# 192 unused 64x64 TensorE products ahead of the first LayerNorm's transposes

**Profiler page.** How to read it: one execution, slowest core, us unless ns; L and a number is a source line. 1 busy time by engine, 2 the same in 40 slices (tenths; PEclk the granted TensorE clock), 3 DMA queues, 4 the chain that set the end, 5 groups by cost and what they waited for, 6 DMA issues and landing times.

```text
span 1640.7 us, 24955 instructions
## 1 busy us (share of the span) xinstructions
PE 1509.3 (92%) x9966; PEld 1021.2 (62%) x9971; DVE 601.6 (37%) x1333; ACT 388.0 (24%) x813; POOL 108.7 (7%) x127
## 2 busy tenths in 40 slices
PE   6998999998896999999889999999978959999998
PEld 3554777775664777775768788878866444333333
DVE  2233322223233322222336755676564061111113
ACT  2222312222222322222223223422331011111112
POOL 2000000000000000000121122211210010000001
PEclk9999999999998999999789999999998979999999
DMA  8333444441532344441522202220120257999970
GB/s 242 103 105 114 153 154 153 153 153 56 155 97 77 129 154 153 153 153 36 169 77 79 79 3 77 78 79 31 75 103 2 103 231 321 403 420 420 420 298 26
DMA packets 149225, 245.60 MB, mean 150 GB/s; under 512 B 17082, under 2 KB 124258, under 8 KB 136850
## 3 DMA queue, kind: packets, MB, share of 16 engines
q1 hardware_dynamic: 147696, 241.75, 42.3%
q0 software_dynamic: 752, 2.29, 0.5%
q10 hardware_dynamic: 690, 0.28, 0.1%
HBM read 243.23 MB, written 1.08 MB: 149 GB/s over the span
## 4 chain that ended last, share of the span: by engine, by line
PE 86%; DVE 6%; ACT 4%; issue 2%; DMA 1%; POOL 1%; ACTq 0%; SPq 0%; DVEq 0%; POOLq 0%
PE wb L891 19%; PE acc L910 9%; PE wb L1007 7%; PE wb L1263 7%; PE wb L789 5%; PE wb L1012 4%; PE acc L867 4%; PE wb L1300 3%; PE acc L1286 3%; PE acc L1208 3%; PE acc L1108 2%; PE acc L1113 2%; PE acc L1100 2%; PE acc L1378 2%; PE wb L792 1%
## 5 line engine op out<-in xcount | busy, mean ns | idle before, releaser
L891 PE MATMUL wb<-hT,W 128*128 128x256 f32 x1408 | 308.0, 379 | 0.6 <-DVE hT L1791 0.6
L891 PEld LDWEIGHTS wb<-hT,W 128*128 128x128 f32 x1408 | 267.4, 190 | 45.1 <-issue 9.6
L910 PE MATMUL acc<-W,work 128*128 128x512 f32 x352 | 154.8, 593 | 2.1 <-DVE work L1879 2.1
L1007 PE MATMUL wb<-hT,W 128*128 128x256 f32 x512 | 122.5, 393 | 0.0
L910 PEld LDWEIGHTS acc<-W,work 128*128 128x128 f32 x352 | 66.7, 190 | 78.4 <-issue 77.4
L1263 PE MATMUL wb<-W,work 128*64 128x512 f32 x512 | 112.7, 592 | 0.0
L1007 PEld LDWEIGHTS wb<-hT,W 128*128 128x128 f32 x512 | 97.5, 196 | 14.1
L1480 ACT ACTIVATE work<-work,cols 128x256 f32<-128x256 f32 x88 | 48.0, 592 | 218.3 <-DVE work L1859 218.2
L1859 DVE TENSOR_TENSOR work<-wb,work 128x512 f32<-128x512 f32 x44 | 30.4, 692 | 166.1 <-PE wb L891 155.9
L789 PE MATMUL wb<-W,hT 128*128 128x384 f32 x256 | 89.8, 501 | 0.8 <-DMA W<-in_w_qkv_a_dram 0.8
L1263 PEld LDWEIGHTS wb<-W,work 128*64 128x64 f32 x512 | 37.1, 137 | 72.0 <-issue 71.9
(11 more groups left out here) (340 smaller groups left out, 1973.9 us busy)
## 6 DMA issues: line engine op xcount, KB each, us to landing
W<-in_experts_gate_up_dram SPq DMA_DIRECT2D x64, 1024.0 KB, 11.6
W<-in_w_up_dram SPq DMA_DIRECT2D x44, 1024.0 KB, 7.6
W<-in_w_down_dram SPq DMA_DIRECT2D x22, 1024.0 KB, 5.0
W<-in_gdn_w_in_dram SPq DMA_DIRECT2D x16, 1024.0 KB, 9.4
wide<-in_experts_down_dram SPq DMA_DIRECT2D x16, 1024.0 KB, 12.2
work<-in_experts_down_dram SPq DMA_DIRECT2D x16, 1024.0 KB, 12.5
W<-in_w_qkv_a_dram SPq DMA_DIRECT2D x24, 512.0 KB, 6.5
W<-in_gdn_w_in_dram SPq DMA_DIRECT2D x16, 512.0 KB, 5.3
```

Source lines behind the costliest of these rows:

```text
L891: ins = pe.matmul(wb[:, bank, half * T:(half + 1) * T], w[:, kt, f * P:(f + 1) * P], hT[:, kt, :], start=kt == 0, stop=kt == KT - 1)
L910: ins = pe.matmul(all_acc[2 * t + n], aT[:, s, f, t * P:(t + 1) * P], w_down(s)[:, f, n * 512:(n + 1) * 512], start=False, stop=False, ski ...
L1007: ins = pe.matmul(wb[:, tile // 2, tile % 2 * T:(tile % 2 + 1) * T], w[:, k, tile % 2 * P:(tile % 2 + 1) * P], hT[:, k, :], start=k == 0, ...
```

**Old kernel.**

| | value |
|---|---|
| median of 3 runs | 1641.55 us |
| lowest, highest | 1640.46, 1641.93 us |
| profiled execution: time, span | 1642.48 us, 1640.7 us |
| mean granted TensorE clock | 0.967 |
| TensorE matmul busy | 1509.3 us (92%), 9966 instructions |
| VectorE busy | 601.6 us (37%) |
| ScalarE busy | 388.0 us (24%) |

**Reference program.**

```python
h = _gdn_mixer(x, ...)                                  # projections, delta rule, product with w_out
x = _layernorm(DEEPNORM_ALPHA * x + h, ln_g[i, 0], ln_b[i, 0])
h = _hier_moe(x, ...)                                   # router logits, top group, top-2 experts, experts
x = _layernorm(DEEPNORM_ALPHA * x + h, ln_g[i, 1], ln_b[i, 1])
x = x + jax.nn.sigmoid(x @ pe_w_gate[i]) * (p[i] @ pe_w_proj[i])
```

**Patch.** Between the mixer and `transpose_hat(0)`, TensorE's program gets 24 rounds of four matmuls, one on each quarter of the array, that wait for no semaphore and whose results nobody reads. An f32 matmul is two instructions for TensorE (the 64 of L1208 are 128 in the trace), so the 96 calls are 192 instructions, and as many weight loads. Each call multiplies a 64x64 corner of the identity by itself, in f32, into a 64x64 piece of banks 2 and 3 of `wb`.

```diff
@@ -1341,6 +1341,11 @@
             feed(1, 3)
             transpose_res(0, 5)
             delta_rule()
+            for n in range(24):
+                for r in (0, H):
+                    for c in (0, H):
+                        pe.matmul(wb[c:c + H, 3 if r else 2, n % 8 * H:(n % 8 + 1) * H], ident[r:r + H, r:r + H],
+                                  ident[r:r + H, r:r + H], start=True, stop=True, skip_group_check=True)
             transpose_hat(0)
             experts()
             route()
```

**Estimate beforehand.** VectorE's chain, not TensorE, was taken to bound the first LayerNorm. Clock gain and late transposes summed to between -0.3 and +0.3 us; adding 0.1 us to the median before gave 1641.7 us, range 1640.3 to 1643.8.

**After the run.** The edit hardly moved the run time (-0.17%).

| | kernel before | changed kernel |
|---|---|---|
| median of 12 runs | 1640.40 us | 1637.43 us |
| lowest, highest | 1637.81, 1641.93 | 1635.88, 1640.17 |
| profiled execution: time, span | 1642.48, 1640.7 | 1637.93, 1636.1 |

The ratio is 0.9983, with a 95% interval of 0.9975 to 0.9992. (The ratios of this document come with their intervals and are not the plain quotient of the two medians, which is 0.9982 here.) The change gains about 2.8 us (1.3 to 4.1), 0.17%. The predicted 1641.7 us and the range from 1640.3 us lie above it. The two profiled executions differ by 4.6 us, more than the medians.

What follows compares the result with a forecast made beforehand.

Steps and rivals of the forecast that it cites:

- VectorE, not TensorE, sets the time around the LayerNorm: At the first LayerNorm: TensorE idles 4.10 us while VectorE and ScalarE work; VectorE then runs without a break through routing.
- The products' length: Ahead of the transposes: 192 added instructions at about 30 ns each take 5.6 us, ending near 1321.5.
- the second case: Ahead of the transposes: four quarters side by side run twice as fast, so the products end near 1319, inside the wait.
- The clock kept over the transposes: At the first LayerNorm's transposes: 2.4 GHz instead of 1.2 GHz, about 0.11 us instead of 0.21 us each, returns about 0.3 us.
- only the two transposes ahead of the first copy are on the path: Between L2122 and the first copy: only these two transposes count, so a kept clock returns about 0.3 us.
- the clock at the gather is as before: At the gather: TensorE idles through the routing with or without the change, so its clock there was expected unchanged.
- The base: Whole kernel: the median before, to which the prediction added 0.1 us to reach 1641.7 us.
- The strongest way to a slower kernel: At the added products: 384 instructions fetched late or at 40 ns and more, transposes near 1324 or later, about 1645 us; slower 8%.

**Why the prediction was wrong.**

**What made the kernel faster.** The main cause, as far as the traces carry it, is TensorE's clock, not at the LayerNorm alone but at the gather of token columns 20 us later. In two executions that reached the LayerNorm about equally late (1301.3 us after TensorE's first instruction before the change, 1299.9 us with it), the stretch from VectorE's first residual add to the first expert matmul took 40.73 us before and 38.63 us after. Of these 2.10 us, 1.20 us are the gather itself (10.08 against 8.88 us), 0.64 us VectorE's multiplication by the gain (3.04 against 2.40 us) and 0.25 us the first copy of the transposed tiles. This agrees with the measured gain of 2.8 us (1.3 to 4.1). With the same calls in a branch that is never taken, the stretch took 40.73 us as well and the kernel 1639.85 us (ratio 0.9999), so the products have to run. With products only ahead of the gather the kernel without the change took 1637.51 us against 1639.16 us (ratio 0.9985, 0.9976 to 0.9994, against 0.9983 for the change); with both sets of products it was 1637.21 us (0.9987). Gains of these sizes do not add, which fits a shared cause. Of 23 executions of the changed kernel, 20 had a mean granted clock of 0.968 to 0.970, and the other three were the slowest; none of 44 of the kernel before was above 0.967.

How much of the average each course carries is not settled. Of five traces without the full products at the LayerNorm, three had a shorter gather (8.83 us, or 7.38 us with products ahead of it) and would be left only about 0.5 us to save up to the gather; they had lost time to a low clock more than 450 us earlier, and no trace shows such an execution with the change. Of three traces of the changed kernel one was slow all the same (40.41 us). The average gain is therefore measured, its largest mechanism is seen in traces and matched by the run with products at the gather only, but the share of executions that it reaches is open.

**That VectorE, not TensorE, sets the time around the LayerNorm: held.** TensorE still idles 1.13 us ahead of the transposes with the products in place. That VectorE then works without a break through the routing is not so: it waits 2.44 us for TensorE's small products ahead of the running sum (L2167), but 2.45 us with the change, so this moved nothing.

**The products' length, 5.6 us at 30 ns each or half of that: the second case came.** Four quarters took 15.8 ns for each instruction, 3.03 us in all, and ended inside the wait.

**The clock kept over the transposes returns 0.3 us at the first copy: held.** The copy started 0.54 us after tile 1 was normalised instead of 0.79 us, 0.25 us earlier. But in one of three traces the clock fell in the middle of tile 1's transposes, products or not.

**That only the two transposes ahead of the first copy are on the path: failed, 0.64 us.** GpSimd multiplies its half of the residual by the gain only after the last of the eight transposes of tile 1, and VectorE's own multiplication does not end until 3.43 to 3.44 us after GpSimd's begins, in all ten traces, whatever the clock. GpSimd's takes 2.35 us, and the 1.08 us left are VectorE's. So the last transpose sets the end of VectorE's step. From the first copy to GpSimd's start it is 1.42 us where the transposes run at 0.50 throughout and 0.79 us where they run at 1.00, and VectorE's multiplication takes 3.04 and 2.40 us. The Trainium skill, page "SBUF — State Buffer", section "SBUF: two separate sides", says that VectorE and GpSimd share a pair of ports under an exclusive lock, which blocks the later of the two where VectorE reads two inputs from SBUF; these traces agree, with 3.04 us for a multiplication of which 1.08 us come after GpSimd's end.

**That the clock at the gather is as before, since TensorE idles through the routing either way: the step that failed most.** The gather does start at 0.50 in every trace of the change, as forecast. What differs is for how long: 5.66 us in the second trace of the kernel before, 3.13 us in the third of the changed one, and half of that time is lost. The forecast put this term at nothing, and it was worth 1.20 us in these two traces. I had read one trace, which showed 3.05 us (with the change that would be no gain), took it for the kernel's course and did not treat the length of the low stretch as something that the start of the gather, 0.9 us earlier, and the clock's course before it could alter. The Trainium skill, page "TensorE: Matmul & The Clock Gate", section "What's actually happening", says that what watches TensorE's activity runs free of the kernel's start, so that the same kernel shows different numbers of slow matmuls from run to run. The traces agree: unchanged code gave 8.83 and 10.08 us for the same gather.

**The base: 1641.55 us from three runs.** Over 12 runs it was 1640.40 us, so 1.15 us of the distance to the measured 1637.43 us is the starting value. The range of 1640.3 to 1643.8 us left no room for a spread of 4.1 us that the kernel before shows by itself, and its lower end allowed for no second saving: counted from 1640.40 us it would have been 1639.15 us, still 1.7 us above the measured time.

**The strongest way to a slower kernel, instructions that come late under full DMA: not at this size.** With twice the products TensorE stood still for 4.23 and 2.24 us and the kernel took 1651.32 us, 11.0 us over the kernel before. The 192 instructions of the change ran without a gap, and the first two of their 3.03 us fell before the DMA was full (0 GB/s from 1312 to 1313 us, 156 in the next microsecond, 426 from 1314). That the fetch of instructions causes those gaps was not tested by itself.

**What to carry to other kernels.**

Products that keep TensorE's clock up are worth reading against the next dense burst of matmuls, even one that follows a long wait: here 1.45 to 2.70 us lay in one gather that began at half clock. A stage that runs at half clock after a wait should be read in two or three traces before a sum is made from it, and the mean granted clocks of the executions without a trace help to tell which of them one trace stands for. Filling has a narrow range: 64 instructions left the clock course of the one execution looked at as it was, 192 gained 2.8 us, and 384 cost 11 us.

**What the runs showed of the hardware.**

- 64x64 f32 products on all four quarters of the array started every 15.8 ns at full clock (192 in 3.03 us) and every 29 ns or so at half clock (96 in 2.84 us, 128 in 3.69 us; 29.6 and 28.8 ns); on two quarters it was about 30 ns at full clock (32 in 1.15 us, the last one's own length left out).
- TensorE stopped for 4.23 us after 241 of 384 such instructions, and for 2.24 us after 128 more, while the DMA moved 401 to 428 GB/s.
- VectorE's two-input multiplication of 1024 columns ended 3.43 to 3.44 us after GpSimd's began in ten traces, and so took anything from 2.40 to 3.04 us.
